# Decode state update: output from the old state, and FFN up-projection weights loaded in larger blocks

## The chip, the cores and the metric

The kernel runs on all 8 cores of one Trainium2 chip. Each core has five engines that run their own instruction streams: TensorE (PE, with its weight load PEld), VectorE (DVE), ScalarE (ACT), GpSimd (POOL) and SyncE (SP), which issues most DMA transfers. Core c takes prompt c and 16 of the 128 decode requests; the cores do not talk to each other. The metric is the device time of the slowest core in microseconds (us).

## The reference

One layer of a hybrid decoder is computed for two groups that share weights: 8 prompts of 2048 positions, and 128 decode requests of one position each. What the change touches is the decode step of the state-space heads, and the up-projection of the FFN:

```
# one decode step, per head: x_t (64), B, C (64 states), h0 (64 x 64)
dec   = exp(dt * a)
h_new = dec * h0 + (dt * x_t) outer B
y     = h_new . C            # then + d_skip * x_t, * silu(z), grouped RMSNorm
...
u = hn @ w_up                # 1024 -> 2*2816, f32 weights in DRAM
u = causal_dwconv(u, ...)    # width 3
x = x + (silu(gate) * val) @ w_down
```

Both the new state of every request and the output are returned.

## The kernel before

The kernel writes its five instruction streams by hand. `Prog.op`, `Prog.group` and `Prog.dma` append to a list for each engine, and put a wait ahead of an instruction where its operands are still being written or read. An engine runs its list in the order of the program text and stops at each wait, so a DMA that SP or POOL has not yet issued is behind everything earlier in that list. `Prog.dma` hands out 10 semaphores for each issuing engine in turn, and a DMA waits until the one ten places before it has landed. `Prog.flush` is a barrier over all engines and all DMAs.

There are three parts with a barrier after each:

- **Decode mixer** (`sample_mixer`), with the loads of `w_in` and `w_out` running beside it on POOL's queue. Its state loop holds the heads as 128 rows (16 requests by 8 groups of 3 heads), three heads a row, 64 by 64 state values a head. Before, it goes in 6 steps of 32 by 64 values: SP loads `Hb`, POOL forms `Tb = dtx * B`, DVE updates `Hb = dec * Hb + Tb` in place, SP stores `Hb`, POOL forms `Tb = Hb * C` in the same tile, DVE sums it over the states into `y_r`. `Hb` has two buffers, `Tb` one. After the loop `y_r` goes through DRAM into another layout, and normalisation and output projection follow.
- **Prompt mixer**, 8 tiles of 256 positions.
- **FFN**, 4 tiles of 512 positions and then the decode rows. POOL issues all loads of `w_up` and `w_down`, which convert f32 to bf16 on the way; then, later in POOL's list, comes the memset of `halo2` and the small copies between `halo2` and the tiles `Rg` and `Rv`, which the width-3 convolution on DVE needs for each block of 128 columns. A matmul group waits for the key `w_up{cc}` of its own block of 128 columns, and each down-projection for all of `w_down`.

Of the kernel before, what the change touches and what calls it, by code (L numbers as in the profile page):

```python
# [9 lines left out]
ALU = mybir.AluOpType  # L10
AX = mybir.AxisListType
# [6 lines left out]
P = 64  # L18
NST = 64
# [178 lines left out]
def TT(out, a, b, op):  # L198
    return lambda e: e.tensor_tensor(out, a, b, op)  # L199
# [8 lines left out]
def STT(out, in0, scalar, in1, op0, op1):  # L208
    return lambda e: e.scalar_tensor_tensor(out, in0, scalar, in1, op0, op1)  # L209
# [10 lines left out]
def pk(b, q0=0, q1=4):  # L220
    return [f"ps{b}"]


def bc(ap, shape):
    return ap.to_broadcast(list(shape))


def build_nc():
    nc = bass.Bass("TRN2", target_bir_lowering=False)

    def dram(name, shape, kind, dt=F32):
        return nc.dram_tensor(name, list(shape), dt, kind=kind).ap()
# [20 lines left out]
    w_up = dram("w_up", [D, 2 * DFF], EI)  # L253
# [23 lines left out]
    p = Prog(nc)  # L277
# [95 lines left out]
    with contextlib.ExitStack() as st1:  # L373
# [8 lines left out]
        for kc in range(8):  # L382
            p.dma("pool", w_in_sb[:, kc, SSDW:INC], w_in[kc * 128:(kc + 1) * 128, SSDW:INC],
                  writes=[f"w_in_b{kc}"])
        for g in range(4):
            p.dma("pool", pw16[:, g, :], pool_w[g], writes=["pw16"])
        for kc in range(8):
            p.dma("pool", w_in_sb[:, kc, 0:SSDW], w_in[kc * 128:(kc + 1) * 128, 0:SSDW],
                  writes=[f"w_in_a{kc}"])
# [355 lines left out]
        def sample_mixer():  # L745
            with contextlib.ExitStack() as sts:
                def sbs(name, shape, dt=F32):
                    return sts.enter_context(nc.sbuf_tensor(name, list(shape), dt))
# [21 lines left out]
                dtx_r = sbs("dtx_r", [128, 3, P])  # L770
                dec_r = sbs("dec_r", [128, 3])
                B_r = sbs("B_r", [128, NST])
                C_r = sbs("C_r", [128, NST])
                Hb = [sbs(f"Hb{i}", [128, 32, NST]) for i in range(2)]
                Tb = sbs("Tb", [128, 32, NST])
                y_r = sbs("y_r", [128, 3, P])
                y_tok = sbs("y_tok", [NS, SSDW])

# [4 lines left out]
                        reads=["hnTs"] + WINB, writes=pk(2))  # L783
                softplus_dt(dt_s[:], ps[0:NS, 2, 0:H], NS, pk(2), "dt_s")
                for g3 in range(3):
# [3 lines left out]
                            reads=["hnTs"] + WINA, writes=pk(b))  # L789
                p.op("act", ACT(zs[:], ps[0:NS, 3:6, :].rearrange("p a b -> p (a b)"), AF.Silu),  # L790
                     reads=pk(3) + pk(4) + pk(5), writes=["zs"])
                for c in range(16):
# [3 lines left out]
                            reads=["hnTs"] + WINB, writes=pk(6))  # L796
                p.op("act", ACT(Rs[:].rearrange("p c b -> p (c b)"), ps[:, 6, 0:16 * NS], AF.Copy),
                     reads=pk(6), writes=["Rs"])
                p.dma("sp", stc_tok[:], st_conv.rearrange("b k c -> (b k) c"), writes=["stc_tok"])
                for half in range(2):  # L800
# [3 lines left out]
                            reads=["stc_tok", "ident"], writes=pk(b))  # L804
                    p.op("dve", CP(stcT[:, half * 8:half * 8 + 8, :, :].rearrange("p c b k -> p c (b k)"),
                                   ps[:, b, 0:384].rearrange("p (c x) -> p c x", c=8)),
                         reads=pk(b), writes=["stcT"])
                cw3 = vecA[:, 16:80].rearrange("p (k c) -> p k c", k=4)

                def bcw(k):  # L810
# [3 lines left out]
                     reads=["accs", "vecA"], writes=["accs"])  # L814
# [4 lines left out]
                for (src, sk, dst, dk) in ((Rs, "Rs", raw_tok, "raw_tok"), (xa_s, "xa_s", xbc_tok, "xbc_tok")):  # L819
                    for q4 in range(4):  # L820
# [4 lines left out]
                             reads=pk(b), writes=[dk])  # L825
                p.dma("sp", conv_s[:, 2, :], raw_tok[:], reads=["raw_tok"], store=True)
                p.dma("act", conv_s[:, 0:2, :], st_conv[:, 1:3, :], store=True)
                for c in range(4):
# [3 lines left out]
                            reads=["hnTs"] + WINB, writes=pk(7))  # L832
                p.op("act", ACT(vTs[:].rearrange("p c b -> p (c b)"), ps[:, 7, 0:4 * NS], AF.Copy),
                     reads=pk(7), writes=["vTs"])
                p.group("pe", [TR(ps[0:NS, 2, i * 128:(i + 1) * 128], vTs[:, i, :], ident[:]) for i in range(4)],
                        reads=["vTs", "ident"], writes=pk(2))
# [6 lines left out]
                for c in range(4):  # L843
# [3 lines left out]
                            reads=["stp_tok0", "stp_tok1", "ident"], writes=pk(b))  # L847
                    p.op("dve", CP(stpT[:, c, :, :].rearrange("p b j -> p (b j)"), ps[:, b, 0:240]),
                         reads=pk(b), writes=["stpT"])
                for g in range(4):  # L850
                    w = 2 << g
                    p.op("dve", lambda e, g=g, w=w: e.tensor_reduce(wsum[:], stpT[:, g, :, 15 - (w - 1):15], AX.X, ALU.add),
                         reads=["stpT"], writes=["wsum"])
                    p.op("dve", TT(wsum[:], wsum[:], vTs[:, g, :], ALU.add), reads=["wsum", "vTs"], writes=["wsum"])
                    p.op("dve", STT(mTs[:, g, :], wsum[:], 1.0 / w, vTs[:, g, :], ALU.mult, ALU.subtract),
                         reads=["wsum", "vTs"], writes=["mTs"])
                for g in range(4):
                    p.op("pe", MM(ps[:, 7, 64 + g * NS:64 + (g + 1) * NS], pw16[:, g, :], mTs[:, g, :]),
                         reads=["pw16", "mTs"], writes=pk(7))
# [8 lines left out]
                     reads=["xbc_tok", "dt_s"], writes=["dtx_s"])  # L868
                p.dma("sp", scr_dtx, dtx_s[:], reads=["dtx_s"], writes=["scr_dtx"])
                p.dma("sp", scr_dec, dec_s, reads=["dec_s"], writes=["scr_dec"])  # L870
                for rep in range(2):
                    p.dma("sp", scr_B[:, rep::2, :], xbc_tok[:, 1536:1792].rearrange("p (g n) -> p g n", g=4),
                          reads=["xbc_tok"], writes=["scr_B"])
                    p.dma("sp", scr_C[:, rep::2, :], xbc_tok[:, 1792:2048].rearrange("p (g n) -> p g n", g=4),
                          reads=["xbc_tok"], writes=["scr_C"])
                p.dma("sp", dtx_r[:].rearrange("p s d -> p (s d)"), scr_dtx.rearrange("b (j f) -> (b j) f", j=8),
                      reads=["scr_dtx"], writes=["dtx_r"])
# [2 lines left out]
                p.dma("sp", C_r[:], scr_C.rearrange("b j n -> (b j) n"), reads=["scr_C"], writes=["C_r"])  # L880
                ssm_in = st_ssm.rearrange("b (j s) f -> (b j) s f", j=8)
                ssm_out = ssm_s.rearrange("b (j s) f -> (b j) s f", j=8)
                it = 0
                for s in range(3):
                    for ph in range(2):
                        hb = Hb[it % 2]
                        hk = f"Hb{it % 2}"
                        it += 1
                        p.dma("sp", hb[:].rearrange("p a n -> p (a n)"), ssm_in[:, s, ph * 2048:(ph + 1) * 2048],
                              writes=[hk])  # L890
                        p.op("pool", TT(Tb[:], bc(dtx_r[:, s, ph * 32:(ph + 1) * 32].unsqueeze(2), [128, 32, NST]),
                                        bc(B_r[:].unsqueeze(1), [128, 32, NST]), ALU.mult),
                             reads=["dtx_r", "B_r"], writes=["Tb"])
                        p.op("dve", STT(hb[:], hb[:], dec_r[:, s:s + 1], Tb[:], ALU.mult, ALU.add),
                             reads=[hk, "dec_r", "Tb"], writes=[hk])
                        p.dma("sp", ssm_out[:, s, ph * 2048:(ph + 1) * 2048], hb[:].rearrange("p a n -> p (a n)"),
                              reads=[hk], store=True)
                        p.op("pool", TT(Tb[:], hb[:], bc(C_r[:].unsqueeze(1), [128, 32, NST]), ALU.mult),
                             reads=[hk, "C_r"], writes=["Tb"])
                        p.op("dve", lambda e, s=s, ph=ph: e.tensor_reduce(y_r[:, s, ph * 32:(ph + 1) * 32], Tb[:], AX.X, ALU.add),  # L900
                             reads=["Tb"], writes=["y_r"])
                p.dma("sp", scr_y.rearrange("b (j f) -> (b j) f", j=8), y_r[:].rearrange("p s d -> p (s d)"),
                      reads=["y_r"], writes=["scr_y"])
                p.dma("sp", y_tok[:], scr_y, reads=["scr_y"], writes=["y_tok"])
# [3 lines left out]
                     reads=["xbc_tok", "D_bc", "scr_dtx"], writes=["dtx_s"])  # L908
                p.op("dve", TT(y_tok[:], y_tok[:], dtx_s[:], ALU.add), reads=["y_tok", "dtx_s"], writes=["y_tok"])
                p.op("dve", TT(y_tok[:], y_tok[:], zs[:], ALU.mult), reads=["y_tok", "zs"], writes=["y_tok"])  # L910
                for g in range(4):
# [3 lines left out]
                     reads=["ssq4", "eps"], writes=["ssq4"])  # L915
                p.op("act", ACT(ssq4[0:NS, :], ssq4[0:NS, :], AF.Exp, scale=-0.5), reads=["ssq4"], writes=["ssq4"])
                for g in range(4):
# [6 lines left out]
                     reads=pk(2) + ["vecA"], writes=["ycatTs_s"])  # L924
                p.dma("sp", xs_in[:], x_s, writes=["xs_in"])
                out_proj(ycatTs, slice(0, NS), NS, ["ycatTs_s", "ycatTs_p"], xs_in, "xs_in", SEQ)
                p.flush()

        sample_mixer()
        with contextlib.ExitStack() as stp:  # L930
            def sbp(name, shape, dt=F32):
# [41 lines left out]
            for h in range(H):  # L973
                p.op("dve", TS(Dmat[:, h, :], ident[:], D_bc[:, h:h + 1], None, ALU.mult),
                     reads=["ident", "D_bc"], writes=["Dmat"])
# [17 lines left out]
            for q in range(6):  # L993
                b = q % 2
                p.op("pe", TR(ps[:, b, 0:128], H32[:, q * 128:(q + 1) * 128], ident[:]), reads=["H32", "ident"],
                     writes=pk(b))
                p.op("act", ACT(Hout[:, q, :], ps[:, b, 0:128], AF.Copy), reads=pk(b), writes=["ybuf"])
                jj, rp = q // 3, (q % 3) * 2
                for a in range(2):
                    h0 = 12 * jj + 6 * a + rp  # L1000
                    p.dma("sp", ssm_p[h0:h0 + 2].rearrange("h p n -> (h p) n"), Hout[:, q, a * 64:(a + 1) * 64],
                          reads=["ybuf"], store=True)
            p.flush()

    with contextlib.ExitStack() as st2:
        def sb2(name, shape, dt=F32):
            return st2.enter_context(nc.sbuf_tensor(name, list(shape), dt))

        w_up_sb = sb2("w_up_sb", [128, 8, 2 * DFF], BF16)
        w_dn_sb = sb2("w_dn_sb", [128, 22, D], BF16)  # L1010
        w_up_v = w_up.rearrange("(k p) c -> p k c", p=128)
        order = []
        for fc in range(22):
            order += [fc, 22 + fc]
        for cc in order:
            p.dma("pool", w_up_sb[:, :, cc * 128:(cc + 1) * 128], w_up_v[:, :, cc * 128:(cc + 1) * 128],
                  writes=[f"w_up{cc}"])
        for fc in range(22):
            p.dma("pool", w_dn_sb[:, fc, :], w_down[fc * 128:(fc + 1) * 128, :], writes=[f"w_dn{fc}"])
        WDN = [f"w_dn{fc}" for fc in range(22)]  # L1020
# [216 lines left out]
```

How the kernel before makes its waits and increments, by code:

```python
        def replay(e, lst):  # L154
            for waits, fn, inc in lst:
                for sem, val in waits:
                    e.wait_ge(sem, val)
                if fn is None:
                    continue
                ins = fn(e)
                if inc is not None:
                    ins.then_inc(inc[0], inc[1])
```

## Time and profile before

| | us |
|---|---|
| runs shown: 2138.11 and 2184.2, median | 2161.16 |
| the profiled execution's own time | 2138.26 |
| span of its slowest core (core 3) | 2136.7 |
| spans of all cores | 2104.7 to 2136.7 |
| PE busy | 1322.1 (62%) |
| DVE busy | 930.7 (44%) |
| ACT busy | 942.5 (44%) |
| POOL busy | 355.4 (17%) |

The busy shares are averages over the three parts. In the decode mixer and at the start of the FFN the PE row of the page's 40 slices is near 0, and in the rest it is between 6 and 8 tenths. The stretches are therefore read one by one.

### The profile page before, as it was taken

The numbers are of one execution on the slowest core, as the hardware profiler recorded it, in microseconds if no ns is written. First come the engines' busy times: TensorE is split into PE (matmuls) and PEld (weight loads), VectorE is DVE, ScalarE is ACT, GpSimd is POOL, SyncE is SP. The second block draws the span as 40 slices with busy tenths as digits, with TensorE's granted clock in tenths as the row PEclk, the third lists the DMA queues.
The fourth block names the chain that finished last, engine by engine and source line by source line (L and its number), as shares of the span: only waits on it lengthen the run. The fifth ranks groups of instructions, "written<-read, shape, count | busy, mean of one in ns | idle before, by whom it ended". The sixth has DMA issues, their size and how long they took to land. (4 is left out here: it accounts for less than half of the span.)

```text
span 2136.7 us, 31334 instructions; the slowest of 8 cores (2104.7 to 2136.7 us)
## 1 busy us (share of the span) xinstructions
PE 1322.1 (62%) x8249; PEld 752.8 (35%) x8249; DVE 930.7 (44%) x1934; ACT 942.5 (44%) x2043; POOL 355.4 (17%) x897
## 2 busy tenths in 40 slices
PE   0210167867676776867667653048788788788653
PEld 0100044545454454544444432013333343343331
DVE  0023363553545454454546321059169168268210
ACT  0110155564746555463655433047177277276112
POOL 1226121211212121111202104321011011011000
PEclk9955577978888897987979776579879889889855
DMA  7944100101001010100101019960210200200200
GB/s 104 135 115 157 45 31 1 60 1 60 1 17 45 1 60 1 60 1 21 41 1 40 1 38 142 123 111 2 84 35 1 89 30 1 89 31 1 75 11 16
DMA packets 75326, 100.33 MB, mean 47 GB/s; under 512 B 52672, under 2 KB 53216, under 8 KB 73505
## 3 DMA queue, kind: packets, MB, share of 16 engines
q0 software_dynamic: 54112, 30.07, 12.0%
q1 hardware_dynamic: 20945, 67.18, 9.6%
q8 instruction: 71, 1.16, 0.2%
q10 hardware_dynamic: 96, 1.08, 0.2%
q14 instruction: 102, 0.84, 0.1%
HBM read 103.90 MB, written 25.56 MB: 61 GB/s over the span
## 5 line engine op out<-in xcount | busy, mean ns | idle before, releaser
L187 PE MATMUL ps<-hn2T,w_up_sb 128*128 128x512 bf16 (+1 forms) x1760 | 334.2, 344 | 96.4 <-ACT ag L195 90.1
L187 PEld LDWEIGHTS ps<-hn2T,w_up_sb 128*128 128x128 bf16 x1760 | 143.7, 100 | 286.6 <-issue 143.7
L209 DVE SCALAR_TENSOR_TENSOR ps<-Rst,vecA,ps 128x256 f32<-128x256 f32 x384 | 182.6, 487 | 95.0 <-ACT ps L195 57.9
L195 ACT ACT_TABLE_LOAD x63 | 80.8, 1283 | 285.6 <-DVE ps L209 97.3
L187 PE MATMUL ps<-w_dn_sb,actT 128*128 128x512 bf16 (+1 forms) x748 | 176.6, 401 | 39.1 <-DVE actT L199 22.9
L209 DVE SCALAR_TENSOR_TENSOR ps<-Rg,vecB,ps 128x512 f32<-128x512 f32 x176 | 132.5, 753 | 125.4 <-POOL Rg L213 97.8
L187 PE MATMUL ps<-hnT,WA 128*128 128x256 bf16 x1280 | 167.7, 282 | 6.6 <-ACT V L195 6.6
L195 ACT ACTIVATE junk<-xin 128x1024 bf16<-128x1024 f32 (+1 forms) x50 | 52.6, 1051 | 244.1 <-DVE xin L199 176.1
L191 PE MATMUL ps<-ident,xin 128*128 128x128 f32 (+1 forms) x264 | 60.7, 407 | 132.7 <-ACT xin L195 97.3
L195 ACT ACTIVATE ps<-ps,vecB 128x512 f32<-128x512 f32 x176 | 132.0, 750 | 17.6 <-ACT Rg L195 1.5
L187 PEld LDWEIGHTS ps<-hnT,WA 128*128 128x128 bf16 x1280 | 128.4, 101 | 25.3 <-issue 8.3
L209 DVE SCALAR_TENSOR_TENSOR ps<-Rv,vecB,ps 128x512 f32<-128x512 f32 x176 | 132.3, 752 | 11.0 <-ACT ps L195 1.1
L199 DVE TENSOR_TENSOR Mh<-Eh,CBsb 128x128 bf16<-128x128 bf16 x384 | 86.1, 225 | 109.7 <-ACT Eh L195 92.5
L195 ACT ACTIVATE Eh<-ps,sm 128x128 bf16<-128x128 f32 x384 | 107.1, 373 | 44.3 <-PE ps L655 41.8
L187 PEld LDWEIGHTS ps<-w_dn_sb,actT 128*128 128x128 bf16 (+1 forms) x748 | 75.2, 101 | 140.1 <-issue 61.4
L187 PE MATMUL ps<-WA,ycatT 128*128 128x512 bf16 x512 | 119.8, 395 | 5.3 <-DVE cdecH L213 3.5
L187 PE MATMUL ps<-WA,hnT 128*128 128x512 bf16 (+1 forms) x512 | 121.0, 400 | 0.8 <-DVE hnT L199 0.8
L191 PEld LDWEIGHTS ps<-ident,xin 128*128 128x128 f32 (+1 forms) x264 | 48.2, 214 | 143.6 <-issue 142.7
L199 POOL TENSOR_TENSOR H<-H,cdecH 128x768 f32<-128x768 f32 x16 | 23.5, 1471 | 452.5 <-DVE cdecH L213 452.5
L187 PE MATMUL ps<-tri,dtA 128*128 128x128 bf16 x768 | 89.4, 246 | 8.9 <-ACT Eh L195 7.9
L191 PE MATMUL ps<-ident,xsT 128*128 128x128 f32 x224 | 48.0, 298 | 72.0 <-ACT xsT L195 50.1
L187 PE MATMUL ps<-negtri,identb 128*128 128x128 bf16 x384 | 83.8, 247 | 0.0
(207 smaller groups left out, 2132.7 us busy)
## 6 DMA issues: line engine op xcount, KB each, us to landing
xin<-x2s SPq DMA_DIRECT2D x32, 512.0 KB
w_up_sb<-w_up POOLq DMA_DIRECT2D x44, 256.0 KB, 21.6
xin<-x_p SPq DMA_DIRECT2D x16, 512.0 KB
xres<-x_p SPq DMA_DIRECT2D x16, 512.0 KB
x2s<-xres SPq DMA_DIRECT2D x16, 512.0 KB
y_p<-xin SPq DMA_DIRECT2D x16, 512.0 KB
Hb<-st_ssm SPq DMA_DIRECT2D x6, 1024.0 KB
ssm_s<-Hb SPq DMA_DIRECT2D x6, 1024.0 KB
```

The lines of the kernel that those rows point to most:

```text
L187: return lambda e: e.matmul(out, lhsT, rhs, start=start, stop=stop)
L191: return lambda e: e.transpose(out, in_, ident)
L195: return lambda e: e.activation(out, in_, func, **kw)
L199: return lambda e: e.tensor_tensor(out, a, b, op)
L209: return lambda e: e.scalar_tensor_tensor(out, in0, scalar, in1, op0, op1)
```

## The change

In the state loop the output is formed from the state as it was loaded: `y = dec * (h0 . C) + dtx * (B . C)`. The scalar `B . C` of each row is made once, ahead of the loop, on DVE (`cb_r`), and two operations on `y_r` behind the loop put the sum together. The loop now goes in 12 steps of 16 by 64 values. A step's first POOL operation reads the loaded `Hb` and writes a tile of its own, `Pb`; the second forms `Tb`. `Hb` still has two buffers, each half as large. In the FFN, `w_up` is loaded in 12 DMAs (ten of 512 columns, two of 256), alternating between the gate and the value half, where there were 44 of 128 columns.

```
--- before.py
+++ after.py
@@ -771,8 +771,10 @@
                 dec_r = sbs("dec_r", [128, 3])
                 B_r = sbs("B_r", [128, NST])
                 C_r = sbs("C_r", [128, NST])
-                Hb = [sbs(f"Hb{i}", [128, 32, NST]) for i in range(2)]
-                Tb = sbs("Tb", [128, 32, NST])
+                Hb = [sbs(f"Hb{i}", [128, 16, NST]) for i in range(2)]
+                Tb = sbs("Tb", [128, 16, NST])
+                Pb = sbs("Pb", [128, 16, NST])
+                cb_r = sbs("cb_r", [128, 1])
                 y_r = sbs("y_r", [128, 3, P])
                 y_tok = sbs("y_tok", [NS, SSDW])
 
@@ -880,25 +882,34 @@
                 p.dma("sp", C_r[:], scr_C.rearrange("b j n -> (b j) n"), reads=["scr_C"], writes=["C_r"])
                 ssm_in = st_ssm.rearrange("b (j s) f -> (b j) s f", j=8)
                 ssm_out = ssm_s.rearrange("b (j s) f -> (b j) s f", j=8)
+                p.op("dve", TT(Tb[:, 0, :], B_r[:], C_r[:], ALU.mult), reads=["B_r", "C_r"], writes=["Tb"])
+                p.op("dve", lambda e: e.tensor_reduce(cb_r[:], Tb[:, 0, :], AX.X, ALU.add), reads=["Tb"], writes=["cb_r"])
                 it = 0
+                PC = 16
                 for s in range(3):
-                    for ph in range(2):
+                    for ph in range(P // PC):
                         hb = Hb[it % 2]
                         hk = f"Hb{it % 2}"
                         it += 1
-                        p.dma("sp", hb[:].rearrange("p a n -> p (a n)"), ssm_in[:, s, ph * 2048:(ph + 1) * 2048],
+                        psl = slice(ph * PC, (ph + 1) * PC)
+                        p.dma("sp", hb[:].rearrange("p a n -> p (a n)"), ssm_in[:, s, ph * PC * NST:(ph + 1) * PC * NST],
                               writes=[hk])
-                        p.op("pool", TT(Tb[:], bc(dtx_r[:, s, ph * 32:(ph + 1) * 32].unsqueeze(2), [128, 32, NST]),
-                                        bc(B_r[:].unsqueeze(1), [128, 32, NST]), ALU.mult),
+                        p.op("pool", TT(Pb[:], hb[:], bc(C_r[:].unsqueeze(1), [128, PC, NST]), ALU.mult),
+                             reads=[hk, "C_r"], writes=["Pb"])
+                        p.op("dve", lambda e, s=s, psl=psl: e.tensor_reduce(y_r[:, s, psl], Pb[:], AX.X, ALU.add),
+                             reads=["Pb"], writes=["y_r"])
+                        p.op("pool", TT(Tb[:], bc(dtx_r[:, s, psl].unsqueeze(2), [128, PC, NST]),
+                                        bc(B_r[:].unsqueeze(1), [128, PC, NST]), ALU.mult),
                              reads=["dtx_r", "B_r"], writes=["Tb"])
                         p.op("dve", STT(hb[:], hb[:], dec_r[:, s:s + 1], Tb[:], ALU.mult, ALU.add),
                              reads=[hk, "dec_r", "Tb"], writes=[hk])
-                        p.dma("sp", ssm_out[:, s, ph * 2048:(ph + 1) * 2048], hb[:].rearrange("p a n -> p (a n)"),
+                        p.dma("sp", ssm_out[:, s, ph * PC * NST:(ph + 1) * PC * NST], hb[:].rearrange("p a n -> p (a n)"),
                               reads=[hk], store=True)
-                        p.op("pool", TT(Tb[:], hb[:], bc(C_r[:].unsqueeze(1), [128, 32, NST]), ALU.mult),
-                             reads=[hk, "C_r"], writes=["Tb"])
-                        p.op("dve", lambda e, s=s, ph=ph: e.tensor_reduce(y_r[:, s, ph * 32:(ph + 1) * 32], Tb[:], AX.X, ALU.add),
-                             reads=["Tb"], writes=["y_r"])
+                p.op("dve", TT(y_r[:], y_r[:], bc(dec_r[:].unsqueeze(2), [128, 3, P]), ALU.mult),
+                     reads=["y_r", "dec_r"], writes=["y_r"])
+                p.op("dve", STT(y_r[:].rearrange("p s d -> p (s d)"), dtx_r[:].rearrange("p s d -> p (s d)"), cb_r[:, 0:1],
+                                y_r[:].rearrange("p s d -> p (s d)"), ALU.mult, ALU.add),
+                     reads=["y_r", "dtx_r", "cb_r"], writes=["y_r"])
                 p.dma("sp", scr_y.rearrange("b (j f) -> (b j) f", j=8), y_r[:].rearrange("p s d -> p (s d)"),
                       reads=["y_r"], writes=["scr_y"])
                 p.dma("sp", y_tok[:], scr_y, reads=["scr_y"], writes=["y_tok"])
@@ -1009,12 +1020,13 @@
         w_up_sb = sb2("w_up_sb", [128, 8, 2 * DFF], BF16)
         w_dn_sb = sb2("w_dn_sb", [128, 22, D], BF16)
         w_up_v = w_up.rearrange("(k p) c -> p k c", p=128)
-        order = []
-        for fc in range(22):
-            order += [fc, 22 + fc]
-        for cc in order:
-            p.dma("pool", w_up_sb[:, :, cc * 128:(cc + 1) * 128], w_up_v[:, :, cc * 128:(cc + 1) * 128],
-                  writes=[f"w_up{cc}"])
+        blocks = []
+        for g4 in range(6):
+            lo, hi = 4 * g4, min(22, 4 * g4 + 4)
+            blocks += [(lo, hi), (22 + lo, 22 + hi)]
+        for (lo, hi) in blocks:
+            p.dma("pool", w_up_sb[:, :, lo * 128:hi * 128], w_up_v[:, :, lo * 128:hi * 128],
+                  writes=[f"w_up{cc}" for cc in range(lo, hi)])
         for fc in range(22):
             p.dma("pool", w_dn_sb[:, fc, :], w_down[fc * 128:(fc + 1) * 128, :], writes=[f"w_dn{fc}"])
         WDN = [f"w_dn{fc}" for fc in range(22)]
```

SP's list in the state loop, before (`Hb0` and `Hb1` are the two buffers, `st_ssm` the old state in DRAM, `ssm_s` the new one; s_dve and s_pool are the engines' counters, d_sp_n a DMA's semaphore):

```order
L123 DMA Hb0<-st_ssm 128x2048
L123 DMA ssm_s<-Hb0 128x2048 [waits s_dve]
L123 DMA Hb1<-st_ssm 128x2048
L123 DMA ssm_s<-Hb1 128x2048 [waits s_dve]
L123 DMA Hb0<-st_ssm 128x2048 [waits d_sp_0,s_pool]
```

and in the changed kernel:

```order
L123 DMA Hb0<-st_ssm 128x1024
L123 DMA ssm_s<-Hb0 128x1024 [waits s_dve]
L123 DMA Hb1<-st_ssm 128x1024
L123 DMA ssm_s<-Hb1 128x1024 [waits s_dve]
L123 DMA Hb0<-st_ssm 128x1024 [waits d_sp_0]
```

The order is the same, load and store in turn, with half the bytes in each; the second load has no wait of its own, but stands behind the first store.

POOL's list in the same loop, before (`Tb` and `Pb` are the products, `dtx_r`, `B_r`, `C_r` the step's inputs):

```order
L199 TENSOR_TENSOR Tb<-dtx_r,B_r 128x2048 [waits d_sp_5,d_sp_7]
L199 TENSOR_TENSOR Tb<-Hb0,C_r 128x2048 [waits s_dve,d_sp_8,s_pool]
L199 TENSOR_TENSOR Tb<-dtx_r,B_r 128x2048 [waits s_pool,s_dve]
L199 TENSOR_TENSOR Tb<-Hb1,C_r 128x2048 [waits s_dve,s_pool]
L199 TENSOR_TENSOR Tb<-dtx_r,B_r 128x2048 [waits s_pool,s_dve]
```

and in the changed kernel:

```order
L199 TENSOR_TENSOR Pb<-Hb0,C_r 128x1024 [waits d_sp_9,d_sp_8]
L199 TENSOR_TENSOR Tb<-dtx_r,B_r 128x1024 [waits d_sp_5,d_sp_7,s_dve]
L199 TENSOR_TENSOR Pb<-Hb1,C_r 128x1024 [waits d_sp_1,s_pool,s_dve]
L199 TENSOR_TENSOR Tb<-dtx_r,B_r 128x1024 [waits s_pool,s_dve]
L199 TENSOR_TENSOR Pb<-Hb0,C_r 128x1024 [waits d_sp_3,s_pool,s_dve]
```

The operation that reads `Hb` moved ahead of the one that makes `Tb`, and now waits for the load's semaphore (d_sp_9, d_sp_1, d_sp_3); before, it waited for DVE's update.

POOL's list at the start of the FFN, as a difference:

```order
-L123 DMA w_up_sb<-w_up 128x8x128 x44
+L123 DMA w_up_sb<-w_up 128x8x512 x10
+L123 DMA w_up_sb<-w_up 128x8x256 x2
 L123 DMA w_dn_sb<-w_down 128x1024 x22
 L217 MEMSET halo2 128x88
```

44 issues became 12; the 22 loads of `w_down` and the memset of `halo2` stay behind them.

## Rows read from the trace of the kernel before

**Rows 1.** The page, first line: spans
```profile
span 2136.7 us, 31334 instructions; the slowest of 8 cores (2104.7 to 2136.7 us)
```

**Rows 2.** Timeline, core 3, state loop: start us, us, engine, line, operation, idle, releaser
```profile
141.05 0.42 SPq L123 DMA_DIRECT2D Hb<-st_ssm  x1
...
147.98 2.35 DVE L209 SCALAR_TENSOR_TENSOR Hb<-Hb,dec_r,Tb 128x2048 f32<-128x2048 f32 x1 [15.54 <-DMA Hb<-st_ssm]
150.41 0.34 SPq L123 DMA_DIRECT2D ssm_s<-Hb  x1
150.60 4.49 POOL L199 TENSOR_TENSOR Tb<-Hb,C_r 128x2048 f32<-128x2048 f32 x1 [2.94 <-DVE Hb L209]
150.79 0.43 SPq L123 DMA_DIRECT2D Hb<-st_ssm  x1
155.19 2.29 DVE L900 TENSOR_REDUCE y_r<-Tb 128x32 f32<-128x2048 f32 x1 [4.86 <-POOL Tb L199]
157.63 3.62 POOL L199 TENSOR_TENSOR Tb<-dtx_r,B_r 128x2048 f32<-128x2048 f32 x1 [2.54 <-DVE y_r L900]
161.36 2.35 DVE L209 SCALAR_TENSOR_TENSOR Hb<-Hb,dec_r,Tb 128x2048 f32<-128x2048 f32 x1 [3.87 <-POOL Tb L199]
...
224.26 1.74 DVE L199 TENSOR_TENSOR dtx_s<-xbc_tok,D_bc 16x1536 f32<-16x1536 f32 x1
```

**Rows 3.** Windows, core 3: us; five engines busy; granted clock, DMA share, GB/s
```profile
151.00:151.50 0.50, 0.00 (x0) 0.00 (x0) 0.00 (x0) 0.00 (x0) 0.50 (x1) 0.50 0.61 262
...
157.00:157.50 0.50, 0.00 (x0) 0.00 (x0) 0.48 (x1) 0.00 (x0) 0.00 (x0) 0.50 0.01 0
```

**Rows 4.** Groups of instructions on POOL: busy us, mean ns, idle
```profile
L199 POOL TENSOR_TENSOR H<-H,cdecH 128x768 f32<-128x768 f32 x16 | 23.5, 1471 | 452.5 <-DVE cdecH L213 452.5
...
L199 POOL TENSOR_TENSOR SA<-V 128x270 f32<-128x270 f32 x32 | 20.3, 634 | 0.0
```

**Rows 5.** Timeline, core 3, first FFN tile, down-projection
```profile
1511.39 1.28 DVE L209 SCALAR_TENSOR_TENSOR xin<-xin,ssq,fnw_bc 128x1024 f32<-128x1024 f32 x1 [3.31 <-ACT ssq L195]
...
1518.05 1.49 DVE L199 TENSOR_TENSOR xin<-ps,xin 128x512 f32<-128x512 f32 x2 [5.37 <-DMA xin<-x2s]
...
1542.62 1.28 DVE L209 SCALAR_TENSOR_TENSOR xin<-xin,ssq,fnw_bc 128x1024 f32<-128x1024 f32 x1 [2.02 <-ACT ssq L195]
1544.04 0.34 SPq L123 DMA_DIRECT2D y_p<-xin  x1
1544.53 2.88 SPq L123 DMA_DIRECT2D xin<-x2s  x2
1548.57 1.06 ACT L195 ACTIVATE junk<-xin 128x1024 bf16<-128x1024 f32 x1 [6.05 <-DMA xin<-x2s]
```

**Rows 6.** Windows, core 6, second store and load
```profile
163.00:163.50 0.50, 0.00 (x0) 0.00 (x0) 0.00 (x0) 0.00 (x0) 0.50 (x1) 0.50 0.61 262
...
171.00:171.50 0.50, 0.00 (x0) 0.00 (x0) 0.00 (x0) 0.00 (x0) 0.50 (x1) 0.50 0.13 49
```

**Rows 7.** Timeline, core 3, FFN start: POOL issuing loads, then DVE
```profile
1298.42 0.87 POOL L123 DMA_DIRECT2D w_up_sb<-w_up  x1 [2.82 <-DMA w_up_sb<-w_up]
...
1373.15 0.87 POOL L123 DMA_DIRECT2D w_up_sb<-w_up  x1 [1.35 <-DMA w_up_sb<-w_up]
...
1394.59 0.53 POOL L123 DMA_DIRECT2D w_dn_sb<-w_down  x1 [1.17 <-DMA w_dn_sb<-w_down]
...
1412.06 0.53 POOL L123 DMA_DIRECT2D w_dn_sb<-w_down  x1 [0.74 <-DMA w_dn_sb<-w_down]
...
1413.27 1.62 DVE L209 SCALAR_TENSOR_TENSOR ps<-Rg,vecB,ps 128x512 f32<-128x512 f32 x2 [97.81 <-POOL Rg L213]
```

**Rows 8.** Windows, core 3: three stretches of weight loads
```profile
8.00:47.00 39.00, 0.80 (x2) 0.36 (x2) 0.53 (x2) 0.00 (x0) 0.19 (x1) 1.00 0.90 126
1350.00:1374.00 24.00, 0.00 (x0) 0.00 (x0) 0.00 (x0) 0.00 (x0) 10.05 (x12) 0.50 1.36 118
1398.00:1412.00 14.00, 0.00 (x0) 0.00 (x0) 0.00 (x0) 0.00 (x0) 4.75 (x9) 0.50 1.09 169
```

## The prediction

> **What bounds the kernel now.** The profiled execution took 2138.26 us, 1.6 more than the span of its slowest core [rows 1]; it is the lower of the two runs shown, 1.1% under their median of 2161.16. The sums below are made against 2138.3.
>
> No one engine is full over the whole span, so I looked first at the 40 slices of the page for stretches in which the PE stands still, and found two that the change touches. In each I read the timeline.
>
> The first is the decode state loop. The timeline there [rows 2] shows one chain: DVE updates `Hb` (2.35 us), POOL multiplies by `C` (4.49), DVE sums (2.29), POOL makes the next `Tb` (3.62), and only then comes the next update, 161.36 − 147.98 = 13.38 us after the last. POOL and DVE take turns because both products share `Tb`. The thing to see is what is *not* in this chain: the load of the next `Hb`. SP issues the store as soon as the update ends (150.41) and the load right behind it (150.79). Both transfers run from about 151.25 to 157.0, 5.8 us for 2 MB [rows 3], while POOL, DVE and POOL work until 161.25. The load has some 4 us to spare.
>
> The second is the start of the FFN. DVE's first convolution starts at 1413.27 after 97.81 us of idling, ended by a POOL copy [rows 7]. That copy and the memset ahead of it stand behind all 66 weight loads in POOL's list, and POOL may have ten in flight: it issues the last load when the twelfth of `w_down` has landed. So the end of this stretch is set by how fast the weights arrive.
>
> **The state loop, step by step.** Six steps of 2048 values become twelve of 1024. Within a step POOL reads the loaded state first (`Pb`), then makes `Tb`; DVE sums `Pb` beside the second, then updates `Hb`; the store follows, and behind the store, in SP's list, the next load. Now POOL's first operation of the next step waits for that load, so the load is in the chain, and the product by `B`, which covered it before, is behind it.
>
> Durations. POOL's fixed part comes from two of its row lengths: (1471 − 634) ns over 768 − 270 elements [rows 4] is 1.68 ns an element, leaving 0.18 us. Half of the two products [rows 2] with that fixed part kept whole: 4.49/2 + 0.09 = 2.34 and 3.62/2 + 0.09 = 1.90. DVE's update of 1024 values with two operands costs 1.28 as the same kind of instruction does elsewhere [rows 5], 0.11 after POOL ends (161.25 to 161.36). Together 5.63 us.
>
> Then the handover: from the end of the update to POOL's next start there is a store, a load and the load's landing. The FFN has the same sequence with the same sizes, 512 KB stored and 512 KB loaded right behind it by SP: a DVE operation ends at 1543.90, and the engine that needs the load starts at 1548.57, 4.67 later; in another instance 1512.67 to 1518.05, 5.38 [rows 5]. I take 4.8, nearer the first, since halving the loop's own 5.8 us of transfer and adding what lies around it also gives about that.
>
> The step is 5.63 + 4.8 = 10.43 us, against 13.38/2 = 6.69 for the same work before. The first POOL operation waits for a load of half the size; before, the 1 MB landed shortly before 147.98 [rows 2], and 512 KB less at 2 MB in 5.8 us is 1.45 earlier, so it starts at about 146.5. The last update ends at 146.5 + 11 × 10.43 + 5.63 = 266.9. The two new operations on `y_r`, 192 values each, add 1.0: 0.42 each by the two lengths of the update (2.35 and 1.28), and 0.1 for each handover. `y_r` is ready at 267.9, where the last sum ended at about 224.3, just as the next operation began [rows 2]: **43 us later**, and the barrier passes it all on.
>
> Bounds. Low: exact halves for POOL, and the load not delayed by the store. The store is issued 0.08 after the update and the load 0.46 after it; a load that hides none of the store's 1.45 would hand over in 4.8 − 1.45 = 3.35, a step is 8.8, the delay 25. With the store in the way and 4.5 it is 38. High: 5.38 makes it 50. On core 6 the second store and load took from about 163.25 to 171.1, 7.9 us and not 5.8 [rows 6], so half of the difference may come on top there, but its span is shorter than core 3's and has room for about half of that; I keep 50.
>
> At nothing I cost: the scalar `B · C` ahead of the loop (two operations on 64 values, beside the first load); DVE's sum of `Pb`, about 1.2, beside POOL's 1.90; twelve SP issues more, which are in the handover; the smaller `Hb`. If the sum's cover were gone, a step would cost 1.2 more.
>
> **The weight loads.** The same bytes, in 12 DMAs for 44. In steady state a block of 128 columns landed every (1373.15 − 1298.42)/32 = 2.335 us; a block of `w_down`, as many bytes, every (1412.06 − 1394.59)/11 = 1.588 [rows 7]. The first has 1024 rows of 512 B in DRAM, the other 128 of 4096 B. If a row costs a fixed time besides its bytes, these two give 0.747 us for 896 rows, 0.83 ns a row over all queues, and 1.481 for the bytes. Now 512 columns are read as rows of 2 KB: 256 rows for each former block, 1.48 + 0.21 = 1.69. The two narrow blocks have 1 KB rows, 1.91. So 40 × 1.69 + 4 × 1.91 = 75.4 instead of 44 × 2.335 = 102.7: **27 us earlier** for the twelfth of `w_down`, the memset and everything behind it. The ten-deep wait still ends on that same landing. POOL's issue time (0.87 each, 44 times) was hidden behind its waits; the first blocks needed by the PE arrive before its operand, and the activations' loads, with some 70 of DVE's 97.81 us left as slack, may come later. Bounds: 0, if row length is not what makes `w_up` slow, and 33, if it comes at `w_down`'s 1.588.
>
> Here a rule of the notes bears on the size. The Trainium skill, "DMA: Bandwidth & Descriptors", section "Why small descriptors are slow (HBM only)", gives a fixed overhead of about 3 cycles per packet at 32 B a cycle. By it a 512 B row costs 19 cycles and a 2 KB row 67 and not 76, which is an estimate of 12% of the 102.7, or 12 us and not 27, and a total of 2169. The trace's own two rates differ by 32%, more than that rule explains.
>
> **Sum.** 2138.3 + 43 − 27 = 2154.
>
> **The rivals.**
>
> *Slices, not row length.* `w_up` may be slow because its DMAs take slices of longer rows in DRAM, which they still do. For it: `w_in`, read in slices of 10 KB out of rows of 16 KB, came at 126 GB/s (bf16 bytes), `w_up` at 118, and `w_down`, whose blocks are contiguous, at 169 [rows 8]. Against it: `w_in`'s rows start at odd offsets and were read by all cores at once at the start. At 126 the gain is 102.7 × (1 − 118/126) = 6.5, and the time 2175; with no gain and the handover at its high end 2188. This is the rival on the slow side: it decides where a block still takes over 2.2 us, and past 2181, 2% over 2138, if the loop costs 43 or more and the loads give nothing.
>
> *Part of it.* If only part of the difference between the two rates is row length, the gain lies between 6.5 and 27, and the time between 2155 and 2175. The 2169 by the skill's rule lies here.
>
> *The load overtakes.* If loads were hidden, POOL would bound the loop at 2.34 + 1.90 a step, 51 us for twelve; `y_r` would be ready near 200, 24 early, and the time 2138 − 24 − 27 = 2087. SP's list speaks against it: a load stands behind a store that waits for DVE. For it there is only a misread order.
>
> *A cheap handover.* The load is not delayed by the store: 2138 + 25 − 27 = 2136.
>
> **How the numbers follow.** Forecast with its bounds (38 to 50 for the loop, 20 to 33 for the loads, so 2143 to 2168): 0.56. Part of it: 0.10. Slices: 0.18, of which 0.08 is past 2181. Cheap handover: 0.11. Load overtakes: 0.04. Something else, 0.01. The predicted time is the likeliest, 2154; the range 2136 to 2184 takes in the cheap handover and most of the slices. Two per cent is about what a measurement of this kernel tells from no change: faster by that 0.04, within it 0.88, slower 0.08.
>
> **What would show it.** In the loop: updates of `Hb` 10.4 us apart, the load's landing as what POOL's `Pb` operation waits for (about 4.8 us each, eleven times), SP waiting for DVE before each store, POOL busy some 4.2 in 10.4. At the FFN: `w_up` landing at 1.7 us per 128 columns, a rate above 150 GB/s, DVE idling about 70 us ahead of its first convolution and not 98. Wrong would be updates under 7 us apart (the load is hidden), or a rate still near 120 (row length does not matter).

## The result, and the profile after

The changed kernel took 2160.22 us (median of 11 runs, 2154.06 to 2230.84). Against the kernel before it is **1.0109 times as long, 95% interval 1.0086 to 1.0132**: slower by about 23 us, clear of the noise and within 2%. The medians over all runs of the kernel before, 2161.16 for the two shown and 2189.97 in the comparison, can't be held against it: they hold disturbed runs, which the ratio leaves out. The forecast was 2154, 16 us slower than its base of 2138.3.

The page's first line:

```profile
span 2152.4 us, 31262 instructions; the slowest of 8 cores (2137.0 to 2152.4 us)
```

The slowest core gained 16 us against [rows 1], but it is another core. Cut at the same points of the program, the two timelines give, as means over the 8 cores in us:

| stretch | before | after | change | forecast |
|---|---|---|---|---|
| first state load issued to `y_r` ready | 81.8 | 130.1 | +48.3 | +43 |
| from there to the first barrier's end | 35.0 | 35.4 | +0.4 | 0 |
| prompt mixer, to the first `w_up` issue | 1026.0 | 1020.1 | −5.9 | 0 |
| first `w_up` issue to the `halo2` memset | 124.9 | 105.2 | −19.7 | −27 |
| from there to the end | 720.5 | 722.4 | +1.9 | 0 |

Together that is +25.0. The first state load itself came 1.2 us earlier, so the mean core gained 23.8, as the ratio says.

**The state loop.** The timeline of core 2, to be held against [rows 2] (start, duration, engine, line, operation, idle time and what ended it):

```profile
135.01 0.43 SPq L123 DMA_DIRECT2D Hb<-st_ssm  x1
...
139.15 2.34 POOL L199 TENSOR_TENSOR Pb<-Hb,C_r 128x1024 f32<-128x1024 f32 x1 [43.74 <-DMA Hb<-st_ssm]
141.45 1.90 POOL L199 TENSOR_TENSOR Tb<-dtx_r,B_r 128x1024 f32<-128x1024 f32 x1
...
143.46 1.28 DVE L209 SCALAR_TENSOR_TENSOR Hb<-Hb,dec_r,Tb 128x1024 f32<-128x1024 f32 x1 [0.65 <-POOL Tb L199]
144.82 0.34 SPq L123 DMA_DIRECT2D ssm_s<-Hb  x1
145.20 0.43 SPq L123 DMA_DIRECT2D Hb<-st_ssm  x1
149.81 2.34 POOL L199 TENSOR_TENSOR Pb<-Hb,C_r 128x1024 f32<-128x1024 f32 x1 [6.47 <-DMA Hb<-st_ssm]
...
154.12 1.28 DVE L209 SCALAR_TENSOR_TENSOR Hb<-Hb,dec_r,Tb 128x1024 f32<-128x1024 f32 x1 [0.58 <-POOL Tb L199]
...
261.99 1.29 DVE L209 SCALAR_TENSOR_TENSOR Hb<-Hb,dec_r,Tb 128x1024 f32<-128x1024 f32 x1 [0.57 <-POOL Tb L199]
...
263.99 1.74 DVE L199 TENSOR_TENSOR dtx_s<-xbc_tok,D_bc 16x1536 f32<-16x1536 f32 x1
```

Updates of `Hb` are 154.12 − 143.46 = 10.66 us apart here, 10.78 on average over the eleven steps (118.5 us); the mean of all cores is 10.87. After each update comes the store (144.82), the load (145.20), and 4.61 us behind the load's issue POOL starts `Pb`, released by the load. POOL's waits from 135 to 265 us confirm it (us in total, times, longest):

```profile
POOL Pb L199 <- DMA Hb<-st_ssm: 116.1, 12, 43.7
```

Less the longest, which is the wait for the loop to begin, eleven waits took 72.4 us, 6.6 each: POOL stands idle through DVE's update, the store and the load. Before, no step but the first waited for a load.

**The weight loads.** POOL's list at the start of the FFN on core 2, to be held against [rows 7]; each issue that waits marks the landing of the DMA ten places before:

```profile
1319.79 8.83 POOL L123 DMA_DIRECT2D w_up_sb<-w_up  x10 [34.36 <-POOLq L164]
...
1351.71 0.55 POOL L123 DMA_DIRECT2D w_dn_sb<-w_down  x1 [5.95 <-DMA w_up_sb<-w_up]
...
1392.81 0.53 POOL L123 DMA_DIRECT2D w_dn_sb<-w_down  x1 [6.39 <-DMA w_up_sb<-w_up]
...
1406.60 0.53 POOL L123 DMA_DIRECT2D w_dn_sb<-w_down  x1 [2.80 <-DMA w_up_sb<-w_up]
...
1425.80 0.53 POOL L123 DMA_DIRECT2D w_dn_sb<-w_down  x1 [0.97 <-DMA w_dn_sb<-w_down]
```

Six blocks of 512 columns landed between 1351.71 and 1392.81, 6.85 us each, 1.71 per former block of 128 columns. Then DVE's first convolution:

```profile
1427.01 1.63 DVE L209 SCALAR_TENSOR_TENSOR ps<-Rg,vecB,ps 128x512 f32<-128x512 f32 x2 [78.46 <-POOL Rg L213]
```

DVE idled 78.46 us ahead of it, where it was 97.81 [rows 7]. The rate during the loads, to be held against [rows 8] (last three columns: granted clock, DMA share, GB/s):

```profile
1350.00:1380.00 30.00, 11.91 (x46) 4.84 (x44) 0.00 (x0) 5.39 (x8) 2.68 (x5) 0.67 1.13 163
1380.00:1400.00 20.00, 0.00 (x0) 0.00 (x0) 0.00 (x0) 0.00 (x0) 1.06 (x2) 0.50 1.17 154
...
1410.00:1426.00 16.00, 0.00 (x0) 0.00 (x0) 0.00 (x0) 0.00 (x0) 5.15 (x11) 0.50 1.07 162
```

From 1350 on it is 154 to 163 GB/s; the step from 118 for `w_up` to 169 for `w_down` is gone.

The profile counts the packets in which the DMA engines move the data. The pages before and after:

```profile
DMA packets 75326, 100.33 MB, mean 47 GB/s; under 512 B 52672, under 2 KB 53216, under 8 KB 73505
```

```profile
DMA packets 43774, 100.33 MB, mean 47 GB/s; under 512 B 7296, under 2 KB 20128, under 8 KB 43489
```

The bytes are the same, and 45,376 packets under 512 B are gone. Those of `w_up` were 44 × 1024 = 45,056: one for each row of a block, 128 columns of bf16, 256 B. So the packet is counted on the bf16 side, half the length of the f32 row in DRAM.

### The profile page after: what moved, and what is told of

It is laid out like the page before. It is cut to its first block and busy times, and to the rows that moved or that the text cites. A ratio compares the mean times of both kernels' runs of the same rounds, so it can differ in the third digit from the quotient of the medians.

```text
span 2152.4 us, 31262 instructions; the slowest of 8 cores (2137.0 to 2152.4 us)
## 1 busy us (share of the span) xinstructions
PE 1308.2 (61%) x8157; PEld 753.0 (35%) x8249; DVE 934.8 (43%) x1950; ACT 942.7 (44%) x2043; POOL 329.2 (15%) x877
## 5 line engine op out<-in xcount | busy, mean ns | idle before, releaser
L187 PE MATMUL ps<-WA,ycatT 128*128 128x512 bf16 x496 | 115.4, 390 | 7.5 <-issue 3.8
L187 PE MATMUL ps<-WA,hnT 128*128 128x512 bf16 (+1 forms) x496 | 112.3, 388 | 4.3 <-issue 3.5
```

The costliest lines, as they stand in the source:

```text
L187: return lambda e: e.matmul(out, lhsT, rhs, start=start, stop=stop)
```

## The experiments

My theory: the loop is longer because the load of the next state is now in its chain, behind a store that waits for DVE; the larger weight blocks are faster by row length; the two add. Rivals: the loop's own instructions are long, or the loads' rate is that of slices and the gain is something else.

### One part of the change alone

**The loop alone** (the 44 weight loads of before):

```
-        blocks = []
...
+        for cc in order:
+            p.dma("pool", w_up_sb[:, :, cc * 128:(cc + 1) * 128], ...)
```

> The state loop of the change with the 44 weight loads of before. Theory (the load of the next state is in the loop's chain): from the first state load's issue to y_r 130 us as in the changed kernel, against 82 before, so the kernel is about 48 us slower than before, ratio 1.022; the stretch from the first w_up issue to the halo2 memset stays at 125 us. Rival (the extra time is not in the loop but in what the larger weight blocks do to the FFN): the loop's 48 us do not reach the end, ratio below 1.01.

Ratio 1.0187 [1.0074, 1.0300], an interval that just takes in the rival's 1.01. The stretches decide: the loop's took 129.1 us, the loads' 124.4, both as expected, and the loop's cost reaches the end. The prompt mixer took 1020.2, as in the changed kernel.

**The loads alone** (the state loop of before):

```
-        for cc in order:
...
+        for (lo, hi) in blocks:
+            p.dma("pool", w_up_sb[:, :, lo * 128:hi * 128], ...)
```

> The 12 larger weight loads with the state loop of before. Theory: the stretch from the first w_up issue to the halo2 memset is 105 us as in the changed kernel, against 125 before, everything behind it moves by 20 us, ratio 0.991. Forecast as it stood: 27 us, ratio 0.987. Rival (the rate is that of slices, row length does not matter): under 7 us, ratio above 0.997.

Ratio 0.9877 [0.9790, 0.9965]. The loads' stretch took 105.7 us, the loop's 81.8, the prompt mixer 1026.5. So the two parts add, and 20 us is what the loads give. POOL's list on core 3, the core of [rows 7]:

```profile
1282.96 8.84 POOL L123 DMA_DIRECT2D w_up_sb<-w_up  x10 [33.16 <-POOLq L164]
...
1307.75 0.87 POOL L123 DMA_DIRECT2D w_up_sb<-w_up  x1 [9.77 <-DMA w_up_sb<-w_up]
...
1369.91 0.53 POOL L123 DMA_DIRECT2D w_dn_sb<-w_down  x1 [2.96 <-DMA w_up_sb<-w_up]
...
1389.05 0.19 POOL L217 MEMSET halo<- 128x88 f32 x1
```

The first eight former blocks (two of the new ones) have landed 24.8 us after the first issue, and the other 36 take 62.2: 1.73 each. The rival of the slices falls: the DMAs still take slices, and are faster. Larger DMAs as such are not the reason either: a DMA of `w_down` carries as many bytes as one of the 44 small ones, and landed every 1.59 us [rows 7]. The rows grew in DRAM (512 B to 2 KB) and in SBUF (256 B to 1 KB) at once, and no run tells which of the two counts.

### The load ahead of the store

```
+                for i in range(NB_H - 1):
+                    load_h(i)
...
+                        if it + NB_H - 1 < 12:
+                            load_h(it + NB_H - 1)
...
-                        p.dma("sp", hb[:].rearrange("p a n -> p (a n)"), ssm_in[:, s, ph * PC * NST:(ph + 1) * PC * NST],
-                              writes=[hk])
```

`load_h(i)` is the removed load, for step i into buffer i modulo `NB_H`; the store stays behind the step's update. With two buffers (`NB_H = 2`) only SP's order differs from the changed kernel:

> The changed kernel with one difference: in SP's list the load of the next state stands ahead of the store of the present one, still two buffers. Theory (the load waits behind the store that waits for DVE): the load now overlaps a step, and what binds is store and load of one buffer in turn, 5.6 us of work plus about 6.6 of store and load per two steps, so updates of Hb about 6.1 us apart and not 10.7, the loop 78 us and not 130, the kernel 52 us faster than the changed one, ratio 0.99 to before. Rival (POOL and DVE themselves are what is long, not the wait for the load): updates still over 9 us apart.

Ratio 0.9869 [0.9721, 1.0017]. The loop took 82.8 us, 47 less than in the changed kernel and 5 more than expected. On its core 2:

```profile
165.52 0.34 SPq L123 DMA_DIRECT2D ssm_s<-Hb  x1
165.79 2.34 POOL L199 TENSOR_TENSOR Pb<-Hb,C_r 128x1024 f32<-128x1024 f32 x1 [1.80 <-DMA Hb<-st_ssm]
168.09 1.90 POOL L199 TENSOR_TENSOR Tb<-dtx_r,B_r 128x1024 f32<-128x1024 f32 x1
...
168.55 0.33 SPq L123 DMA_DIRECT2D Hb<-st_ssm  x1
170.10 1.28 DVE L209 SCALAR_TENSOR_TENSOR Hb<-Hb,dec_r,Tb 128x1024 f32<-128x1024 f32 x1 [0.57 <-POOL Tb L199]
...
172.61 2.34 POOL L199 TENSOR_TENSOR Pb<-Hb,C_r 128x1024 f32<-128x1024 f32 x1 [2.61 <-DMA Hb<-st_ssm]
```

From the third on, updates stand 6.0 to 6.8 us apart on this core; the third itself came 10.3 behind the second, since its load had to wait for the first store to empty the buffer, which is most of the 5 us. POOL still waits for nearly every load, but for 2.6 us at 172.61 and not 6.5, because the load is issued before the step's update ends. The order of two lines in SP's list alone gives back what the new loop cost.

With four buffers:

> The changed kernel with four state buffers and the load of each state issued three steps ahead. Theory: the wait for loads is gone and POOL binds with its two products, 2.34 + 1.90 = 4.24 us a step; the loop is 58 us and not 130, the kernel 72 us faster than the changed one, ratio 0.979 to before. Rival: POOL and DVE exclude each other while DVE's update reads two tiles of SBUF, so that the update (1.28) stands between POOL's two products; the step is then 4.24 + 1.28 + 0.2 for handovers = 5.7 us, the loop 74 us, ratio 0.987. The Trainium skill, "SBUF — State Buffer", section "Who interferes with whom", states that a DVE instruction with two SBUF inputs and a GpSimd instruction that reads SBUF exclude each other for the whole instruction; in the kernels run so far no such pair overlapped in this loop.

Ratio 0.9805 [0.9698, 0.9913], which fits both. The loop took 70.5 us, near the rival's 74 and not the theory's 58. The timeline of core 7:

```profile
149.98 1.90 POOL L199 TENSOR_TENSOR Tb<-dtx_r,B_r 128x1024 f32<-128x1024 f32 x1 [1.23 <-DVE Hb L209]
151.84 2.34 POOL L199 TENSOR_TENSOR Pb<-Hb,C_r 128x1024 f32<-128x1024 f32 x1
152.00 3.26 DVE L209 SCALAR_TENSOR_TENSOR Hb<-Hb,dec_r,Tb 128x1024 f32<-128x1024 f32 x1 [1.03 <-POOL Tb L199]
...
155.19 1.21 DVE L907 TENSOR_REDUCE y_r<-Pb 128x16 f32<-128x1024 f32 x1
155.41 1.90 POOL L199 TENSOR_TENSOR Tb<-dtx_r,B_r 128x1024 f32<-128x1024 f32 x1 [1.23 <-DVE Hb L209]
...
157.26 2.34 POOL L199 TENSOR_TENSOR Pb<-Hb,C_r 128x1024 f32<-128x1024 f32 x1
```

No load is waited for any more, but the update at 152.00 lasts 3.26 us where it took 1.28 in the changed kernel, and POOL's next product waits for it: steps of 5.42 us. POOL's `Pb` product began just before it, kept its 2.34 and ended at 154.18; the update ends at 155.26, as if its 1.28 had begun when the product was all but done. DVE's sum, which reads one tile, is not longer beside POOL (1.21). So the update and a POOL product exclude each other. The rule of the Trainium skill named in the expectation agrees with these rows.

### What the weight stretch lost

Which of two things made 20 us of 27? The first FFN tile's activation loads run beside the first weights. Two kernels leave them out:

```
+                if row0 > 0:
                   p.dma("sp", xt[0:nr, :], x2s[...], ...)
```

> The changed kernel without the four activation loads of the first FFN tile (the buffers hold ones instead; the first 512 positions' output is left out by this). Theory: the 2.335 us per 128 columns of the prediction came from a window in which these loads ran too, so the larger blocks save about 36 x (2.20 - 1.73) = 17 us behind that window and little in it. Without these loads the stretch from the first w_up issue to the halo2 memset falls from 105 to about 96 us here, and to about 117 with the 44 small blocks, a difference of still 20. Rival: the larger blocks lost the missing 7 us to the activation loads alone; then the stretch falls to about 96 here and hardly at all (above 122) with the small blocks.

> The same with the 44 small weight blocks (state loop of the change). Theory: the stretch from the first w_up issue to the halo2 memset falls from 124 to about 117 us. Rival: it stays above 122.

The stretch took 98.7 us with the large blocks and 119.6 with the small ones (one execution each). Split by landings, means over the cores in us:

| kernel | first 8 former blocks | next 36 | first 12 of `w_down` |
|---|---|---|---|
| small blocks (before) | 24.9 | 79.2 | 20.4 |
| small, no activation loads | 22.4 | 77.0 | 19.8 |
| large blocks (the change) | 23.0 | 62.3 | 19.4 |
| large, no activation loads | 17.0 | 62.2 | 19.0 |

The rival falls: without the activation loads the large blocks gain 20.9 us, hardly more than the 19.7 with them and still 6 short of 27, and the small blocks come in below 122. The theory's two totals were 2.6 us too low and its difference was right. The activation loads move where the gain arises: in the first eight blocks it is 1.9 with them and 5.4 without, in the next 36 it is 16.9 with them, 2.20 to 1.73 a block, and 14.8 without.

So the 27 was too much mainly because the 2.335 of the prediction was too high. Its window of 32 blocks was held on one core. Two more rows of the list in [rows 7] cut it up, one for the landing of the eighth block and one for that of the last:

```profile
1313.55 0.87 POOL L123 DMA_DIRECT2D w_up_sb<-w_up  x1 [0.78 <-DMA w_up_sb<-w_up]
...
1392.89 0.53 POOL L123 DMA_DIRECT2D w_dn_sb<-w_down  x1 [0.94 <-DMA w_up_sb<-w_up]
```

Up to 1313.55, beside the activation loads, six blocks came every 2.52 us; from there to the window's end at 1373.15 the other 26 came every 2.29; the last ten, which the window left out, every 1.97. On the mean core the same window gives 2.27, and all 36 blocks behind the eighth 2.20.

### The wait behind POOL's list, and a better version

In the next kernel the halo work of the first FFN tile is on DVE, so it no longer stands behind the weight loads:

```
-        p.op("pool", MS(halo2[:], 0.0), ...)
...
+                        if first:
+                            p.op("dve", MS(R[:, 0:2], 0.0), writes=[rk + "h"])
...
+                        p.op("dve" if first else "pool", CP(halo2[:, cc, :], R...), ...)
```

> The changed kernel with the halo work of the first FFN tile on DVE and not on POOL, behind whose list of weight loads it stood. Theory (POOL's list holds the convolutions back, not the weights): the first tile's up-projection runs while weights arrive, its down-projection starts when the last of w_down has landed, about 121 us behind the first w_up issue and not 190, and the kernel is 67 us faster than the changed one, ratio 0.98 to before. Rival (the weights themselves bind the first tile, so the gate costs nothing): under 15 us gained, ratio above 1.00.

Ratio 0.9862 [0.9790, 0.9934]. The first down-projection started 132.4 us after the first `w_up` issue (mean of the cores; 188.8 in the changed kernel, 208.3 before). So 56 us are won of the 67. DVE's list on core 5:

```profile
1386.90 0.06 DVE L217 MEMSET Rg<- 128x2 f32 x1
1387.15 1.62 DVE L209 SCALAR_TENSOR_TENSOR ps<-Rg,vecB,ps 128x512 f32<-128x512 f32 x2 [0.18 <-DVE Rg L217]
1388.67 0.16 DVE L213 COPY halo<-Rg 128x2 f32<-128x2 f32 x1
...
1390.62 0.68 DVE L199 TENSOR_TENSOR actT<-ag,ps 128x512 bf16<-128x512 f32 x1
1391.25 0.06 DVE L217 MEMSET Rg<- 128x2 f32 x1
```

A pair of blocks now takes 4.35 us of DVE, back to back (1391.25 − 1386.90), and 22 pairs 96 us: DVE has become the bound of this tile. The weights are in well before that. POOL issued its last load, ten behind the landing that it waited for, at 1432.19; the last one landed at 1444.5, and the down-projection began at 1464.13:

```profile
1432.19 0.53 POOL L123 DMA_DIRECT2D w_dn_sb<-w_down  x1 [0.71 <-DMA w_dn_sb<-w_down]
```

```profile
1464.13 2.29 PE L187 MATMUL ps<-w_dn_sb,actT 128*128 128x512 bf16 x5 [9.82 <-issue]
```

Last, everything together: loads three ahead in four buffers, the first tile's halo work on DVE, and the product with `C` on DVE:

```
-                        p.op("pool", TT(Pb[:], hb[:], bc(C_r...
+                        p.op("dve", TT(Pb[:], hb[:], bc(C_r...
```

> The changed kernel with four state buffers and loads three ahead, the product with C on DVE and not on POOL, and the first FFN tile's halo work on DVE. Theory: POOL's one product (1.90) and DVE's two instructions with two SBUF inputs (1.28 each) exclude each other and DVE's sum (1.22) runs beside POOL's, so a step is 1.90 + 2 x 1.28 + 0.3 = 4.7 us and not the 5.42 of the run with loads ahead; the loop is 61 us, 21 less than before; the loads give 20 and the gate 67, together 108, ratio 0.95. Rival (no exclusion; the update was slow beside POOL for another reason): DVE alone binds at 3.8 a step, the loop 51 us.

**2039.8 us, ratio 0.9554 [0.9465, 0.9643]**: faster than both kernels. The loop took 64.3 us. On core 5:

```profile
147.08 1.28 DVE L209 SCALAR_TENSOR_TENSOR Hb<-Hb,dec_r,Tb 128x1024 f32<-128x1024 f32 x1 [0.55 <-POOL Tb L199]
148.28 1.22 DVE L199 TENSOR_TENSOR Pb<-Hb,C_r 128x1024 f32<-128x1024 f32 x1
148.51 2.75 POOL L199 TENSOR_TENSOR Tb<-dtx_r,B_r 128x1024 f32<-128x1024 f32 x1 [1.54 <-DVE Hb L209]
...
149.60 1.22 DVE L907 TENSOR_REDUCE y_r<-Pb 128x16 f32<-128x1024 f32 x1
151.36 1.28 DVE L209 SCALAR_TENSOR_TENSOR Hb<-Hb,dec_r,Tb 128x1024 f32<-128x1024 f32 x1 [0.54 <-POOL Tb L199]
...
184.23 1.23 DVE L199 TENSOR_TENSOR Pb<-Hb,C_r 128x1024 f32<-128x1024 f32 x1 [2.56 <-DMA Hb<-st_ssm]
185.44 0.33 SPq L123 DMA_DIRECT2D Hb<-st_ssm  x1
...
185.87 0.37 SPq L123 DMA_DIRECT2D ssm_s<-Hb  x1
...
192.01 0.33 SPq L123 DMA_DIRECT2D Hb<-st_ssm  x1
```

The first six steps (151.36 − 147.08 is one) are 4.28 us, between the two expectations. Here POOL's product (148.51) is issued after DVE's `Pb` (148.28) and is the one that lengthens, 2.75 where it takes 1.90; DVE's product keeps its 1.22. The exclusion shows from the other side.

The last five steps are 5.7 to 6.6 us on this core: the loads bind again. DVE's `Pb` waits for each (2.56 at 184.23), and the loads leave SP 6.3 to 6.6 apart, as in 185.44 to 192.01. In SP's list a load waits until the store that empties its buffer has landed, and the next store stands behind that load; no run was made with another order. The mean step is 5.05 us, and the loop of 64.3 lies above both expectations, 61 and 51. In all the kernel is about 95 us shorter than before, of 108 expected: 17 of 21 came in the loop, 76 of 87 in the loads and the first tile.

## Why the prediction was right or wrong

*The state loop, +43.* The mechanism was right in each step: SP's list puts the load behind the store, POOL waits for it eleven times, POOL's products take 2.34 and 1.90, the update 1.28. Measured +48.3. The size was 5 us short. The handover was taken as 4.8; on core 2 the step of 10.78, less the 5.59 from `Pb`'s start to the update's end, leaves 5.19, and on the mean core the step was 10.87 where 10.43 was forecast: eleven times 0.44 is 4.8 us. The 4.8 came from two instances on one core and leaned to the shorter of them [rows 5]; in the loop the longer, 5.38, was nearer. Why it was is not shown. The first landing (4.14 us after its issue, 5.5 assumed) gave 1.3 back, and core 3's own loop, the base of the 43, was longer (83.2) than the mean. One sign was stated wrongly: "about 4.8 us each" is the handover, but POOL also stands idle during the update, so its waits were 6.6.

*The weight loads, −27.* **This is the step that failed**: the term was mis-sized, 19.7 measured. The new price was right (1.73 per former block, 1.69 forecast), by the straight line through two row lengths. The former price was not: 2.335 came from one window on one core, six blocks of it beside the activation loads and the faster last ten left out; from the ninth block on the mean core took 2.20 (79.2 / 36). And the forecast let the same saving apply to the first eight blocks, which gave 1.9 us instead of 5.1. For the other 36 it had 22.2 (32 × 0.64, and 4 narrow ones × 0.43), and 16.9 came. `w_down` gave 1.0 back. That is 3.2 + 5.3 − 1.0 = 7.5 of the 7.6 by which 27.3 was too much.

The mechanism, a fixed cost for each row, fits: with rows four times as long a block came 21% sooner in the steady part (2.20 to 1.73 us). The 12 us by the small-descriptor rule of the Trainium skill named in the prediction went by the rows of 512 B and 2 KB in DRAM. The packets that the profile counts are 256 B and 1 KB; an estimate by the same rule, 11 cycles for 256 B and 35 for 1 KB, then gives 20%. The measured 21% agrees with that.

*At nothing.* POOL's issues, the operations ahead of the loop and DVE's sum beside POOL cost nothing, as said. The prompt mixer was 5.9 us shorter in the changed kernel, which nobody forecast. It was so in the profiles of all five kernels with the long loop (1018.2 to 1020.8 us) and in none of the five with a short one (1023.9 to 1026.5), though the program of that stretch is the same in all. The records link it to TensorE's clock: the mean granted clock over that stretch was 0.833 to 0.835 of full speed in the five (mean of the cores) and 0.826 to 0.829 in the others, and core by core the stretch is mostly shorter where the clock was higher. Why more was granted behind a long loop was not tried and stays open.

*The sum.* 43 − 27 = +16 was forecast. The two terms came to 48.3 − 19.7 = +28.6, near twice that, since both erred to the same side. The prompt mixer's −5.9 took part of it back, and the total was +23.8 on the mean core. So it is partly luck that 2160 lies so near 2154 and inside the narrow bounds of 2143 to 2168; "within 2%", on which the chance mainly stood, held.

*The rivals.* "Slices, not row length" fell with the run of the loads alone. The gain of 19.7 lies just under the forecast's lower bound of 20, so within the numbers of "Part of it" (chance 0.10), though for another reason than the one given there: the price of before was too high. "A cheap handover" (3.35 us) fell by the 5.19. "The load overtakes" did not happen in the changed kernel, but when it was made to happen the loop became 70.5 us and not 51: it had counted POOL alone, and missed that DVE's update and POOL's products exclude each other.

## What to carry to other kernels

When a step is reordered so that its first operation reads what a DMA brings, ask what now stands ahead of that DMA in its issuing queue: a load behind a store that waits for compute is in the chain. More buffers in the same order were not tried; by the list alone they would not move that load ahead of that store. A price per transfer must come from a stretch in which nothing else moves, and from more than one core, or be taken as a bound. And when two engines are made to overlap for the first time, their solo durations are lower bounds.

## What the runs showed of the hardware that was not expected

DVE's update with two operands in SBUF took 1.28 us alone and 3.26 beside a POOL product that began 0.16 earlier; POOL's product took 1.90 alone and 2.75 beside a DVE product that began 0.23 earlier. The one that came second shows the wait as a longer duration, not as idle time. A DVE sum over one tile (1.21) was not affected. Weights in packets of 256 B came every 2.20 us for 512 KB of f32, in packets of 1 KB every 1.73. And a state load of 512 KB issued behind a store of the same size released POOL 4.6 us after its issue, in a loop with all eight cores at work.
